# The place of the next group's RG-LRU weights in the weight queue of a two-layer hybrid decoder step

### Which function is being tuned?

```python
for i in range(DEPTH):                       # i = 0: RG-LRU, i = 1: short conv
    hn = _rmsnorm(x, norm_mix_pre[i])
    if i % N_MIXERS == 0:
        m, cb, hT = _rglru_block(hn, ...)    # z = hn @ w_in; causal conv; gates; scan; (hs * gelu(gate)) @ w_out
    else:
        m, cb = _shortconv_block(hn, ...)    # z = hn @ w_in; conv of cg * v; (bg * c) @ w_out
    x = x + _rmsnorm(m, norm_mix_post[i])
    f = _swiglu(_rmsnorm(x, norm_ffn_pre[i]), ...)   # (silu(x @ wg) * (x @ wu)) @ wd, D_FF = 2816
    x = x + _rmsnorm(f, norm_ffn_post[i])
```

### What does the change do?

R_AT alone is rewritten: the ten RG slots of the next group stand ahead of the FFN slots j = 9, 11, 12, 13 and 16 in the fetch list, where they stood ahead of j = 2, 6, 10 and 14. R_FIRST, which is the list for the first group, is unchanged.

```diff
 R_FIRST = [0, 1, 8, 2, 4, 3, 9, 6, 5, 7]
-R_AT = {2: [0, 1, 8], 6: [2, 3], 10: [4, 5, 9], 14: [6, 7]}
+R_AT = {9: [0, 1, 8, 2], 11: [3, 4], 12: [5], 13: [9, 6], 16: [7]}
```

### What does the profiler show before the change?

How to read it: one execution, slowest core, us unless ns; L and a number is a source line. 1 busy time by engine, 2 the same in 40 slices (tenths; PEclk the granted TensorE clock), 3 DMA queues, 4 the chain that set the end, 5 groups by cost and what they waited for, 6 DMA issues and landing times.

```text
span 1536.0 us, 23687 instructions; the slowest of 8 cores (1519.6 to 1536.0 us)
## 1 busy us (share of the span) xinstructions
PE 1470.2 (96%) x9480; PEld 929.5 (61%) x9480; DVE 759.6 (49%) x1322; ACT 766.8 (50%) x1276; POOL 158.7 (10%) x304
## 2 busy tenths in 40 slices
PE   5787999999899999999999999999999999999996
PEld 2444666666566666666666566666666666666664
DVE  4985321386577623632056576872552226664213
ACT  3996212435679834621243479884551133453122
POOL 2011110101011101011010101110101100101100
PEclk9889999999999999999999999999999999999999
DMA  9778694737797556969292958764859826485901
GB/s 192 130 124 145 109 169 73 111 62 134 141 147 122 96 114 134 187 94 165 44 151 42 171 114 143 118 108 88 180 132 147 152 46 110 79 152 82 173 7 76
DMA packets 48206, 182.98 MB, mean 119 GB/s; under 512 B 5344, under 2 KB 5344, under 8 KB 47584
## 3 DMA queue, kind: packets, MB, share of 16 engines
q0 software_dynamic: 43200, 157.31, 61.4%
q1 hardware_dynamic: 4896, 24.16, 4.8%
HBM read 329.58 MB, written 9.14 MB: 221 GB/s over the span
## 4 chain that ended last, share of the span: by engine, by line
PE 88%; DMA 6%; ACT 3%; DVE 2%; issue 0%; POOL 0%; SPq 0%; POOLq 0%; DVEq 0%; ACTq 0%
PE PS L532 88%; DMA WR<-wts 5%; ACT AR L488 2%; ACT L488 1%; DVE AR L488 1%; DVE HNT L488 0%; DVE X L488 0%; DVE Y L488 0%; DMA X<-xin 0%; ACT RSTD L488 0%; POOL WR L493 0%; ACT SQ L488 0%; DVE G L488 0%; ACT SIL L488 0%; SPq L493 0%
## 5 line engine op out<-in xcount | busy, mean ns | idle before, releaser
L532 PE MATMUL PS<-HNT,WR 128*128 128x355 bf16 (+4 forms) x6144 | 967.6, 318 | 31.9 <-DMA WR<-wts 24.0
L532 PEld LDWEIGHTS PS<-HNT,WR 128*128 128x128 bf16 x6144 | 604.9, 99 | 382.7 <-DMA WR<-wts 27.2
L532 PE MATMUL PS<-AR,WR 128*128 128x355 bf16 (+1 forms) x2304 | 362.2, 315 | 11.6 <-ACT AR L488 11.6
L532 PEld LDWEIGHTS PS<-AR,WR 128*128 128x128 bf16 x2304 | 224.2, 97 | 140.5 <-ACT AR L488 12.7
L493 POOL DMA_DIRECT2D WR<-wts x300 | 158.5, 531 | 1297.2 <-PE PS L532 1271.1
L488 DVE TENSOR_TENSOR AR<-SIL,PS 128x355 bf16<-128x355 f32 (+1 forms) x264 | 135.2, 523 | 316.1 <-PE PS L532 293.8
L488 ACT ACTIVATE SIL<-PS 128x355 f32<-128x355 f32 (+1 forms) x264 | 120.6, 467 | 319.7 <-PE PS L532 308.2
L488 ACT ACTIVATE SQ<-PS 128x355 bf16<-128x355 f32 (+1 forms) x192 | 89.8, 468 | 254.7 <-PE PS L532 254.7
L488 ACT ACT_TABLE_LOAD x119 | 152.7, 1283 | 3.1 <-PEq L414 1.1
L488 DVE TENSOR_TENSOR Y<-Y,RSTD 128x1420 f32<-128x1420 f32 (+2 forms) x50 | 78.5, 1574 | 97.8 <-ACT RSTD L488 97.6
L488 DVE TENSOR_TENSOR SQ<-SQ 128x710 bf16<-128x710 bf16 (+3 forms) x72 | 33.8, 469 | 185.1 <-ACT SQ L488 184.1
(11 more groups left out here) (46 smaller groups left out, 434.0 us busy)
## 6 DMA issues: line engine op xcount, KB each, us to landing
WR<-wts POOLq DMA_DIRECT2D x300, 512.0 KB, 9.3
yout<-X SPq DMA_DIRECT2D x10, 710.0 KB, 11.3
Y<-xin SPq DMA_DIRECT2D x8, 710.0 KB, 10.8
HNT<-xin SPq DMA_DIRECT2D x4, 1420.0 KB, 14.2
X<-xin SPq DMA_DIRECT2D x4, 355.0 KB, 5.7
X<-xin SPq DMA_DIRECT2D x2, 710.0 KB, 13.0
yout<-X SPq DMA_DIRECT2D x4, 355.0 KB, 2.3
PST<-pst SPq DMA_DIRECT2D x1, 460.0 KB, 8.4
```

The costliest lines, as they stand in the source:

```text
L532: return e.matmul(out(), now(lhsT), now(rhs), start=a, stop=z)
```

### How long did it take before?

| | |
|---|---|
| median of 3 runs (lowest to highest) | 1536.6 us (1535.99 to 1537.97) |
| profiled execution: its own time, span of its slowest core (core 7) | 1537.58 us, 1536.0 us |
| PE (matmul) busy | 1470.2 us, 96% |
| VectorE / ScalarE busy | 759.6 us, 49% / 766.8 us, 50% |
| weight slots fetched | 300, 157.31 MB as bf16 |
| chain that ended last | PE 88%, DMA 6%, ScalarE 3%, VectorE 2% |

### Did it help?

The kernel needs nearly the same time, 0.20% more.

The changed kernel is slower: 1540.02 us against 1536.86 us (medians of 20 runs each), a ratio of 1.0020 with a 95% interval of 1.0013 to 1.0027. On a second chip the ratio was 1.0036 (1.0004 to 1.0067). The forecast was 1526 us. The profiled execution took 1540.07 us, its slowest core's span is 1538.3 us. In some runs, of either kernel, one die runs at a lower clock (up to 1799.35 us); the ratios, and the means over several runs, leave these runs out.

The account below looks back on a forecast made before the run. TensorE, 96% busy, was taken to bound the kernel; 7.7 us of weight waits plus about 1.3 and 1.7 us of slow matmuls, 10.7 us, off 1536.6 gave 1525.9 us, predicted as 1526, range 1521 to 1535.

Parts of the forecast that it names:

- two waits for weights, 4.83 and 2.90 us: Second FFN up of the first and second groups, only tile 0 ready: both waits should vanish, 7.7 us together.
- nothing is added, since the same 300 slots are fetched: Whole fetch list: the change only moves slots forward, so no cost offsets the 10.7 us gain.
- sum of 10.7 us: Both changed stages, on the path that ends last: 7.7 us of waits plus about 1.3 and 1.7 us of slow matmuls.
- the slow matmuls behind them: Behind each weight wait, 48 matmuls take 8.80 us and 16 take 4.27 us; about 1.3 and 1.7 us come back.
- one fast core as evidence: Whole kernel before: core 1 at 1519.6 us against 1536.0 on core 7 shows such a time is in reach.
- The rival named: Reordered RG blocks meet a late RG slot: two waits of about 10 us, ending at 1546 us; slower had chance 0.08.

### Why was the prediction wrong?

**The cause.** The kernel became slower because a new fetch list made the list scheduler write a new instruction order, from the changed stages into the next group's first FFN, and that order is worse. With the new list and the old order of every engine the kernel was faster than before, ratio 0.9976 (0.9964 to 0.9988); with the new list and its own order it was slower, 1.0020 (1.0013 to 1.0027). Two kernels that differ in the order alone, both with half of the x tiles' bytes left out, took 698.8 us (new order) and 693.8 us (old) on the mean core, over the three stretches in which the difference lies (from tile 1's short conv projection of group 0 to tile 0's of group 2, less 234.9 us in between that every kernel needs alike; 697.8 us in the kernel before). On a core of each that waits neither for weights nor behind x tiles it was 6.1 us.

**Right: what stood in the way, and that it goes.** The prediction read two waits for weights, 4.83 and 2.90 us, as FFN slots standing behind RG slots that nobody needed yet. Counted along the list, the weights that ended them are indeed FFN slots 6 and 2 (landed at 403.53 and 870.06 us), each the next one behind RG slots. After the change no wait for weights is left in those two stages on any core, and the stretch with the second wait fell from 41.9 to 39.7 us on the mean core.

**Wrong first: "nothing is added, since the same 300 slots are fetched".** This step failed. The prediction's sum of 10.7 us (the two waits, and the slow matmuls behind them) moved weights and left everything else where it was, although the kernel's order is computed from the list. The new order interleaves the RG blocks otherwise. In the stage of group 1 TensorE waits twice for SiLU, 0.60 us each time. Behind it, in the first FFN of group 2, it runs 13 tile-0 units (16 matmuls each) ahead of tile 1's sums of squares (32 and 176 matmuls) where the old order ran 11 (32 and 144), so that too few are left to cover VectorE's normalisation of tile 1 (HNT). Core 3 of the changed kernel, and then core 7 of the kernel before:

```profile
1119.45 26.92 PE L532 MATMUL PS<-HNT,WR 128*128 128x354 bf16 x176
1146.20 1.37 PE L532 MATMUL PS<-SQ,ONES 128*128 128x354 bf16 x8
1147.41 3.27 PE L532 MATMUL PS<-HNT,WR 128*128 128x354 bf16 x19
1150.85 0.33 PE L532 MATMUL PS<-HNT,WR 128*128 128x354 bf16 x1 [0.17 <-DVE HNT L488]
...
1152.84 67.34 PE L532 MATMUL PS<-HNT,WR 128*128 128x354 bf16 x442 [0.17 <-DVE HNT L488]
```

```profile
1120.76 22.05 PE L532 MATMUL PS<-HNT,WR 128*128 128x354 bf16 x144
1142.65 1.37 PE L532 MATMUL PS<-SQ,ONES 128*128 128x354 bf16 x8
1143.86 16.42 PE L532 MATMUL PS<-HNT,WR 128*128 128x354 bf16 x107
```

From 1147.41 to 1152.84 us the changed kernel issues 23 matmuls, which take 3.5 us at the 0.152 us a matmul of its longest row (67.34 us for 442): 1.9 us lost here, and 0.76 us at each of the two SiLU waits (the 48 matmuls from 989.58 us should end 7.3 us later, the next start at 997.65 us). That is 3.4 us on this core; the old order's own wait of 0.41 us for a square, absent here, takes a little off it, and the two kernels with half of the x tiles put the order at 3.0 us in this stretch (446.6 against 443.6 us). The stretch grew by 5.3 us on the mean core; with the new list and the old order it grew by 2.9 us, most of it at the wait behind the x tile.

**Wrong second: the gain was mis-sized.** With the old order kept, the new list gave 0.24%, 3.7 us, where 10.7 us were forecast; the mean core gained about 1 us, because the list helps the late cores only: the three stretches together took 693.2 to 702.6 us, by core, in the kernel before and 696.6 to 701.1 us with the list alone. DMA time itself is short there: from 355 to 405 us weights and x tiles use 98.7% of it on the slowest core. Taking the RG slots out of the FFN slots' way left ScalarE standing 6.0 us before the x tile that has to land there too, and TensorE waiting about 2 us behind it, in the first stage near the place of the weight wait. The trace of before had shown ScalarE's wait already (core 7):

```profile
409.24 1.39 ACT L488 ACTIVATE SQ<-Y 128x1420 bf16<-128x1420 f32 x1 [6.38 <-DMA Y<-xin]
```

It cost nothing there, because TensorE, late by its weight wait, had matmuls to run without a gap from 403.58 us on. The square starts 29.4 us after the start of tile 1's short conv projection there and 29.0 us after it in the changed kernel: the weights came earlier, the x tile did not. When the x tiles brought half the bytes, the old list's weight waits shrank too (on the mean core from 2.3 and 1.6 us to 0.7 and 0.5 us), and both lists in the old order needed the same, 693.5 and 693.8 us. A shorter queue for one consumer did not make the window wider. Why the x tile of the second stage lands some 3 us later after tile 1's projection than before (its square starts 28.3 to 29.3 us after the start of that projection with the new list in the old order, 25.3 us on the two cores of before without a weight wait there) stays open.

**Wrong third: one fast core as evidence.** The prediction took core 1, at 1519.6 us, as a time in reach for core 7, at 1536.0 us. Of those 16.4 us, 6.9 us had arisen before the change acts (core 1 reaches the short conv projection of group 0 at 333.4 us, core 7 at 340.3 us). The other 9.5 us do lie in the two stretches with the weight waits (210.6 and 39.5 us on core 1, 215.4 and 44.2 us on core 7): the waits were priced about right, and what went unpriced is what takes their place.

**The rival named was not the one that came.** The prediction's way to a slower kernel, 1546 us, had RG slots arrive late. In the two changed stages TensorE waits for no weight on any core, RG or other. That rival named the reordering by the scheduler, but priced it by late weights alone.

### What carries over to other kernels?

Where a scheduler computes the order from a list, a change of the list is two changes, and they must be priced apart: build the new list with the old order frozen, and see which of the two the time follows. A wait that ends with a DMA, in a window where the DMA engines are full, is worth only what the next consumer of that window leaves of it; ask which transfer ends last once this one is early, and which in-order engine will stand in front of it. Look in the trace of before for waits that hide beneath the one to be removed. And look for what the old order's slack was covering, such as spare tile-0 units over a normalisation.

### What was not expected of the hardware?

Five waits of TensorE of 0.17 us each, one matmul apart, cost 1.9 us and not 0.9 us: each broken-off matmul shows 0.33 us from start to end where a run issues one every 0.152 us. Here the idle column understates the chain of short waits by half.

Halving the four x tiles of a group (710 KB each) shortened the weights' own landing: the issues from 355 to 405 us took 16.0 us in the median with the whole tiles and 14.5 us with half of them (changed kernel, mean of the eight cores' medians, on two chips). Single cores scatter more than that, 14.4 to 17.4 us and 12.6 to 16.5 us.
